# The last MLP pass of a decoder step takes the seven-product form of the passes before it

### What does this kernel compute?

```python
hmid = rmsnorm(x, p['norm_mlp']) @ p['w_up']          # 1024 -> 4096
x = x + jnp.square(jax.nn.relu(hmid)) @ p['w_down']   # 4096 -> 1024
...
y_prompt = rmsnorm(hp, norm_final)
y_sample = rmsnorm(hs, norm_final)
```

### Which lines change?

The fourth pass takes the path of the other three: the loop of weight loads runs one pass further, and TensorE, VectorE and ScalarE call the same functions for pass 3, outside their loops, without the look-ahead to a next pass. The eight ordinary tiles and their helpers go. The transposes of features 0 to 511 now stand behind products 8 and 9 and write the slot banks (`fin_bank`); those of features 512 to 1023 stand behind the last product and write the aux banks, chunks 0 and 1 after the read of product 12, chunks 2 and 3 after that of product 13; those of the sample tokens come last. The token output, the sample output and the norm row move to the region of the normalised activations (R_2), since the old places now hold hidden blocks. (`ring_slot`, `quad_bank`, `product` and `up_tile` are not changed.)

```diff
--- before.py
+++ after.py
@@ -76,7 +76,7 @@
 FF_CHUNKS = D_FF // D
 CHUNK_STEPS = 22
 T_LAST = T_MLP + CHUNK_STEPS * (FF_CHUNKS - 1)
-T_END = T_LAST + 16
+T_END = T_LAST + CHUNK_STEPS
 UP_SPLIT = (0, 1, 2, 3, 4, 6, 8, 9)
 QUAD_SPLIT = (5, 7, 10, 11, 12, 13, 14, 15, 16, 17, 18, 19, 20, 21)
 QUAD_SUMS = {0: (0, "S4"), 2: (7, "S1"), 3: (7, "S2"), 5: (7, "S3"), 6: (7, "S4")}
@@ -187,8 +187,8 @@
         pool_rows = at("pool_rows", [NS * PBUF, D], R_1 + 12288)
         mem_hi = at("mem_hi", [P, KT, MEM], R_4, R32)
         mem_lo = at("mem_lo", [P, KT, MEM], R_4 + 8192, R32)
-        y_tok = at("y_tok", [P, NCH, D], R_4)
-        gain_row = at("gain_row", [P, D], R_4 + SZ + 8192)
+        y_tok = at("y_tok", [P, NCH, D], R_2)
+        gain_row = at("gain_row", [P, D], R_2 + 16384)
         g = R_4 + SZ
         cbuf = [at(f"cbuf{k}", [P, TAPS - 1 + TT], g + 2112 * k) for k in range(2)]
         hbuf = [at(f"hbuf{k}", [P, SEQ], g + 4224 + 2048 * k) for k in range(2)]
@@ -211,7 +211,7 @@
         bc_cols = at("bc_cols", [P, 8, 2 * NS], g + 13440)
         mem_tok = at("mem_tok", [P, 2, D], g)
         k_tok = at("k_tok", [P, 2, D], g + 8192)
-        ys_tok = at("ys_tok", [NS, D], g)
+        ys_tok = at("ys_tok", [NS, D], R_2 + 20480)
         vT = at("vT", [P, KT, MEM], g)
         cache = [at(f"cache{k}", [P, 2, D], R_1 + 8192 * k) for k in range(CR)]
         sq = [at(f"sq{k}", [P, TT], R_4N + 2080 * k) for k in range(2)]
@@ -481,6 +481,9 @@
                 return aux[:, 0:2, :]
             return slot[0] if q == 0 else aux[:, 2:4, :]
 
+        def fin_bank(c):
+            return slot[c // 2][:, c % 2, :]
+
         def two_units(t):
             return t.rearrange("p (u k) m -> p u k m", u=2)
 
@@ -582,7 +585,7 @@
             load_up(2, 0, T_MLP + 2)
             load_up(3, 0, T_MLP + 4)
             load_second_quad(0)
-            with sp.Fori(1, FF_CHUNKS - 1) as i:
+            with sp.Fori(1, FF_CHUNKS) as i:
                 sp.wait_ge(lo_ready, T_MLP - CHUNK_STEPS + 15 + i * CHUNK_STEPS)
                 load_raw_quad(i)
                 load_up(0, 0, T_MLP, i)
@@ -590,12 +593,6 @@
                 load_up(2, 0, T_MLP + 2, i)
                 load_up(3, 0, T_MLP + 4, i)
                 load_second_quad(i)
-            for u in range(4):
-                load_up(u, FF_CHUNKS - 1, T_LAST + (0, 0, 2, 4)[u])
-            for u in range(4):
-                m = (u + 1) % 2
-                sp.wait_ge(lo_ready, T_LAST + 6 + 2 * u)
-                sp.dma_start(w_raw[:, m], down[:, FF_CHUNKS - 1, :, u * UW:(u + 1) * UW]).then_inc(raw_landed[m], 16)
             for c in range(NCH):
                 sp.wait_ge(fin_ev, c + 1)
                 sp.dma_start(o["y_prompt"][0, c * P:(c + 1) * P, :], y_tok[:, c, :]).then_inc(out_y, 16)
@@ -775,7 +772,7 @@
             pool.wait_ge(vt_ev, 4)
             pool.dma_start(o["memv_prompt"][0, 0].rearrange("(m p) h d -> p m (h d)", p=P), v_tok[:]).then_inc(out_kv, 16)
             add_squares(24)
-            pool.wait_ge(gemm_done, T_LAST)
+            pool.wait_ge(gemm_done, T_LAST + 8)
             pool.dma_start(gain_row[:], a["norm_final"].rearrange("(o d) -> o d", o=1).to_broadcast([P, D])).then_inc(gain_in, 16)
             pool.wait_ge(out_y, 16 * (NCH + 1))
             pool.wait_ge(out_kv, 32)
@@ -1194,31 +1191,15 @@
                     else:
                         split_hi_up(act, n - 10, i, 1)
 
-            def last_up(k):
-                act.wait_ge(gemm_done, T_LAST + k + 1)
-                split_hi_last(k + 2)
-                act.wait_ge(evacuated[k % 2], uses(T_LAST + k) + 2)
-                nc.scalar.activation(rt[k % 2][:], rt[k % 2][:], ACT.Square).then_inc(ff_sq, 1)
-                act.wait_ge(ff_sq, 8 * (FF_CHUNKS - 1) + k + 1)
-                nc.scalar.activation(c_hi[:, k, :], rt[k % 2][:], ACT.Copy).then_inc(ff_hi, 1)
-
-            def split_hi_last(k):
-                if k >= 8:
-                    act.wait_ge(gemm_done, T_LAST + k - 1)
-                split_hi_up(act, k, 0, FF_CHUNKS - 1)
-
             for k in range(8):
-                last_up(k)
-            for k in range(4):
-                split_hi_last(k + 10)
+                ff_up(k, FF_CHUNKS - 1)
+            for n in range(10):
+                act.wait_ge(gemm_done, T_LAST + 8 + n + 1)
+                split_hi_quad(act, n + 4, FF_CHUNKS - 1)
             for c in range(NCH):
                 act.wait_ge(fin_mm, c + 1)
-                nc.scalar.activation(fin_junk[:, c, :], aux[:, c, :], ACT.Square, accum_out=stats[:, c:c + 1])
-                nc.scalar.activation(y_tok[:, c, 0:512], aux[:, c, :], ACT.Copy).then_inc(fin_copy, 1)
-                if c == 1:
-                    split_hi_last(14)
-                if c == 3:
-                    split_hi_last(15)
+                nc.scalar.activation(fin_junk[:, c, :], fin_bank(c), ACT.Square, accum_out=stats[:, c:c + 1])
+                nc.scalar.activation(y_tok[:, c, 0:512], fin_bank(c), ACT.Copy).then_inc(fin_copy, 1)
             for c in range(NCH):
                 act.wait_ge(fin_mm, NCH + c + 1)
                 ins = nc.scalar.activation(fin_junk[:, 4 + c, :], aux[:, c, :], ACT.Square, accum_out=stats[:, 4 + c:5 + c])
@@ -1817,7 +1798,7 @@
                 tiles = x[:, 4 * q + row:4 * q + row + 3:2, half * HALF:(half + 1) * HALF]
                 nc.vector.tensor_tensor(tiles, bank[:, :, 0:HALF], tiles, ALU.add).then_inc(quad_read, 1)
 
-            def quad_step(n, i):
+            def quad_step(n, i, final=False):
                 q, j = n // 7, n % 7
                 dve.wait_ge(gemm_done, T_MLP + 8 + n + 1 + i * CHUNK_STEPS)
                 bank = quad_bank(n)
@@ -1828,7 +1809,7 @@
                     weight_sum(*QUAD_SUMS[n], i)
                 if n < 10:
                     split_lo_quad(dve, n + 4, i)
-                if n >= 12:
+                if n >= 12 and not final:
                     split_lo_up(dve, T_MLP + CHUNK_STEPS + n - 12, n - 12, i)
 
             with dve.Fori(0, FF_CHUNKS - 1) as i:
@@ -1839,15 +1820,9 @@
                     quad_step(n, i)
                 chain.end(FF_CHUNKS - 1)
             for k in range(8):
-                relu_scaled(T_LAST, k)
-                split_lo_up(dve, T_LAST + k + 2, k + 2)
-                dve.wait_ge(ff_hi, 20 * (FF_CHUNKS - 1) + k + 1)
-                hidden_lo(c_lo[:, k, :], c_hi[:, k, :], rt[k % 2][:]).then_inc(ff_lo, 1)
-            for k in range(8):
-                if k < 6:
-                    split_lo_up(dve, T_LAST + k + 10, k + 10)
-                dve.wait_ge(gemm_done, T_LAST + 8 + k + 1)
-                nc.vector.tensor_tensor(halves(x[:, k, :]), in_slot(k % 2), halves(x[:, k, :]), ALU.add).then_inc(evacuated[k % 2], 1)
+                ff_up(k, FF_CHUNKS - 1)
+            for n in range(14):
+                quad_step(n, FF_CHUNKS - 1, True)
 
             dve.wait_ge(fin_sq, 1)
             nc.vector.tensor_tensor(stats[:, 12:16], stats[:, 0:4], stats[:, 4:8], ALU.add).then_inc(fin_sum, 1)
@@ -2421,53 +2396,47 @@
                 up_tile(k)
             for n in range(14):
                 product(n)
-            with pe.Fori(1, FF_CHUNKS - 1) as i:
+            def up_pass(i):
                 for k in range(8):
                     if k < 2:
                         pe.wait_ge(quad_read, (7, 9)[k] - 14 + i * 14)
                     up_tile(k, i)
+
+            def later_product(n, i):
+                if n == 3:
+                    pe.wait_ge(quad_read, -1 + i * 14)
+                product(n, i)
+
+            with pe.Fori(1, FF_CHUNKS - 1) as i:
+                up_pass(i)
                 for n in range(14):
-                    if n == 3:
-                        pe.wait_ge(quad_read, -1 + i * 14)
-                    product(n, i)
-            for k in range(8):
-                if k < 2:
-                    pe.wait_ge(quad_read, (7, 9)[k] + 14 * (FF_CHUNKS - 2))
-                up_tile(k, 0, T_LAST)
-            n0 = 16 * (FF_CHUNKS - 1)
-            def turn_x(c, k):
-                return nc.tensor.transpose(aux[:, c, k % 4 * P:(k % 4 + 1) * P], x[:, k, c * P:(c + 1) * P], ident[:])
+                    later_product(n, i)
+            up_pass(FF_CHUNKS - 1)
+            before = 14 * (FF_CHUNKS - 1)
+            def turn_x(bank, c, k):
+                return nc.tensor.transpose(bank[:, k % 4 * P:(k % 4 + 1) * P], x[:, k, c * P:(c + 1) * P], ident[:])
 
             def turn_xs(k):
                 return nc.tensor.transpose(slot[0][0:NS, k // 4, k % 4 * P:(k % 4 + 1) * P], x[:, k, SEQ:TT], ident[:])
 
+            for n in range(14):
+                later_product(n, FF_CHUNKS - 1)
+                if n in (8, 9):
+                    pe.wait_ge(quad_read, before + (7, 9)[n - 8])
+                    for c in (2 * n - 16, 2 * n - 15):
+                        for k in range(4):
+                            last = turn_x(fin_bank(c), c, k)
+                        last.then_inc(fin_mm, 1)
+            for c in range(NCH):
```

(34 more changed lines are left out.)

### What does the profiler show before the change?

One profiled execution on the slowest core, in us unless ns is written; L12 is line 12 of the kernel. 1 busy time (PEld: TensorE's weight loads), 2 busy tenths in 40 slices (PEclk: granted clock), 3 DMA queues, 4 the chain that ended last, 5 costly groups with the idle time before them and its releaser, 6 DMA issues.

```text
span 1217.4 us, 23170 instructions
## 1 busy us (share of the span) xinstructions
PE 1181.8 (97%) x9550; PEld 1139.7 (94%) x9550; DVE 794.5 (65%) x1271; ACT 537.9 (44%) x954; POOL 224.6 (18%) x223
## 2 busy tenths in 40 slices
PE   7999999999999999899999999999999999999995
PEld 6999999999889999899999998589999999999995
DVE  5777885577888978944445356335885895894423
ACT  5444544544555778522244235434542542543321
POOL 4000007455112376600010036001000000000000
PEclk9999999999999999999999999999999999999998
DMA  7423234334342977343326359614233323304221
GB/s 241 129 69 103 70 94 144 110 103 116 98 146 82 286 210 229 100 145 100 106 103 243 104 178 342 242 36 151 93 101 108 102 73 104 103 0 156 70 70 71
DMA packets 146089, 156.12 MB, mean 128 GB/s; under 512 B 6954, under 2 KB 135150, under 8 KB 145693
## 3 DMA queue, kind: packets, MB, share of 16 engines
q1 hardware_dynamic: 118864, 126.89, 32.2%
q10 hardware_dynamic: 24976, 17.22, 4.9%
q0 software_dynamic: 2160, 10.74, 2.4%
HBM read 138.74 MB, written 16.75 MB: 128 GB/s over the span
## 4 chain that ended last, share of the span: by engine, by line
PE 91%; DVE 5%; ACT 1%; issue 1%; DMA 1%; POOL 0%; SPq 0%; DVEq 0%; ACTq 0%
PE slot L439 50%; PE slot L2381 15%; PE aux L2412 6%; PE slot L2412 3%; PE slot L2217 3%; PE aux L2012 2%; PE aux L2004 1%; PE aux L2277 1%; PE aux L2003 1%; DMA w_raw<-in_w_in 1%; PE slot L2325 1%; PE aux L1944 1%; PE aux L2078 1%; PE slot L2183 1%; PE slot L2334 1%
## 5 line engine op out<-in xcount | busy, mean ns | idle before, releaser
L439 PE MATMUL slot<-a_hi,w_hi 128*128 128x260 f32 x1392 | 292.3, 291 | 0.0
L439 PE MATMUL slot<-a_hi,w_lo 128*128 128x260 f32 x1392 | 280.0, 283 | 0.0
L439 PE MATMUL slot<-a_lo,w_hi 128*128 128x260 f32 x1392 | 279.3, 282 | 0.0
L417 ACT ACTIVATE w_hi<-w_raw 128x1024 fp32r<-128x1024 f32 x124 | 131.1, 1057 | 260.0 <-PE slot L439 223.1
L424 DVE TENSOR_TENSOR w_lo<-w_raw,w_hi 128x1024 fp32r<-128x1024 f32 x95 | 119.2, 1255 | 180.4 <-ACT w_hi L417 180.4
L439 PEld LDWEIGHTS slot<-a_hi,w_hi 128*128 128x128 f32 x1392 | 215.5, 189 | 8.8 <-issue 8.3
L439 PEld LDWEIGHTS slot<-a_lo,w_hi 128*128 128x128 f32 x1392 | 214.2, 188 | 0.0
L439 PEld LDWEIGHTS slot<-a_hi,w_lo 128*128 128x128 f32 x1392 | 214.2, 188 | 0.0
L2381 PE MATMUL slot<-b_hi,w_hi 128*128 128x260 f32 x512 | 103.2, 283 | 0.0
L2381 PE MATMUL slot<-b_hi,w_lo 128*128 128x260 f32 x512 | 103.2, 283 | 0.0
L2381 PE MATMUL slot<-b_lo,w_hi 128*128 128x260 f32 x512 | 103.0, 283 | 0.0
(11 more groups left out here) (454 smaller groups left out, 2479.2 us busy)
## 6 DMA issues: line engine op xcount, KB each, us to landing
w_raw<-in_w_in SPq DMA_DIRECT2D x32, 1024.0 KB, 5.8
w_raw<-in_w_up SPq DMA_DIRECT2D x16, 1024.0 KB, 5.4
w_raw<-in_w_down SPq DMA_DIRECT2D x10, 1024.0 KB, 5.0
sring<-in_state_ssm SPq DMA_DIRECT2D x16, 512.0 KB, 4.7
out_ssm_sample<-sring ACTq DMA_DIRECT2D x16, 512.0 KB, 5.5
w_raw<-in_w_ssd_proj SPq DMA_DIRECT2D x8, 1024.0 KB, 5.0
cache<-in_cache_mem_k SPq DMA_DIRECT2D x8, 1024.0 KB, 8.9
cache<-in_cache_mem_v SPq DMA_DIRECT2D x8, 1024.0 KB, 7.9
```

Source lines behind the costliest of these rows:

```text
L417: nc.scalar.activation(w_hi[:, t % 2], w_raw[:, t // 2 % 2, :, t % 2 * P:t % 2 * P + P], ACT.Copy).then_inc(hi_ready, 1)
L439: last = nc.tensor.matmul(slot[t % 2][:, h, 0:HALF], w[:, t % 2, k, :], act[:, k, h * HALF:(h + 1) * HALF], start=(start and k == 0 and n ...
```

### What were the times without the change?

| what | value |
|---|---|
| median of 3 runs | 1218.69 us (1217.83 to 1219.64) |
| profiled execution: its time, and the span of its trace | 1219.09 us, 1217.4 us |
| TensorE busy | 1181.8 us, 97% of the span |
| VectorE busy | 794.5 us, 65% |
| ScalarE busy | 537.9 us, 44% |
| granted TensorE clock, mean of the span | 0.994 |
| share of TensorE in the chain that ended last | 91% |

### Faster or slower?

The kernel now needs 0.58% less time.

The kernel takes 1211.25 us with the change (median of 9 runs, 1210.35 to 1215.70) against 1218.69 us without (median of 9, 1217.83 to 1219.90): ratio 0.9942, 95% interval [0.9933, 0.9951], or 6.0 to 8.2 us less.

What follows compares the result with a forecast made beforehand. Where the change acts, TensorE was taken to bound the kernel. Down stage 6.1 us plus tail 0.9 us gave 7.0 us gained, shaded slightly for switches, hence 1212.0 us, between 1210.8 and 1214.0.

Steps and rivals of the forecast that it cites:

- The up tiles: Last pass's up phase: stays at 46.12 us despite VectorE's and ScalarE's larger seven-product preparation, ending at 1153.14.
- Down stage: Last pass, behind the up tiles: fourteen products and sixteen transposes end at 1195.80 in place of 1201.89, 6.1 us gained.
- Tail: Behind the last product: squares end near 2.9 us after it instead of 3.77, 0.9 us more gained.
- A shade of 0.3 us: Last pass: the summed gain of 7.0 us shaded slightly for four more switches between products and transposes.
- Counter-case: Last pass's products: VectorE some 0.5 us later per product gives back 7 us, about 1219 us; no separate chance given.

Runs made afterwards that it cites:

- second execution: The changed kernel run again unedited, beside the kernel before on the experiments' chip: 1211.46 us, ratio 0.9945 [0.9929, 0.9962].

### Why was the prediction right?

It forecast 1212.0 us, 6.7 less than before; 7.4 less was measured in the first comparison, 6.4 in a second one (1211.46 against 1217.89 us), and 6.9 in the trace behind the start of the last up tiles, in two executions alike. The half microsecond on either side lies within the scatter of the stretch ahead of the last pass (the same up tiles start 1105.7 to 1108.8 us into the traces), and is no merit or fault of the forecast. **The main cause is 48 matmuls fewer on the engine that has next to no idle time there**: with 48 matmuls put back into the last pass (two of its products computed twice) the down stage, from the end of the up tiles to the end of the products, went from 42.62 to 48.38 us, and the kernel from 1211.46 to 1217.34 us: 5.9 of the 6.4 us gained in that comparison.

- *The up tiles would not take longer, though VectorE and ScalarE do more beside them.* Right: 46.13 us, before 46.12. The price had been read from the pass before, which already did that work behind TensorE.
- *Down stage: 40.91 us for fourteen products, as in the pass before, plus 1.75 us for sixteen transposes, against 48.75.* Right: 42.62 us measured, 42.66 forecast. By parts the gain is 5.77 us of matmuls (an eighth of the 46.13 us that 384 take), plus 0.87 us, since 24 transposes stood ahead of the end of the last tile and 16 stand ahead of the end of the last product, less about 0.5 us that come with TensorE's wait for VectorE at the second product (0.61 us between two matmuls in place of 0.12), which the ordinary tiles did not have: 6.13 us in the trace.
- *Tail 0.9 us shorter, because only two of four chunks wait for VectorE's last read.* Right that the early turn of two chunks is the gain, and close in size: ScalarE's squares end 2.92 us behind the products (2.9 forecast, 3.77 before); 0.79 us arrive at the end, since VectorE takes over from ScalarE 0.06 us later than before. With all four chunks made to wait, the tail grew by 1.06 us and the kernel took 1212.67 us, against 1211.46. But the forecast took the 2.9 us from the wait for that last read, two chunks' turns and two squares; in the trace the chain runs over the first chunk's turn and all four squares in a row (1198.06 to 1200.50). The first trace of the changed kernel, where the products end at 1197.58:

```profile
1197.32 0.90 PEld L2417 LDWEIGHTS aux<-ident,x 128*128 128x128 f32 x8
1198.44 0.85 PEld L2417 LDWEIGHTS aux<-ident,x 128*128 128x128 f32 x8 [0.23 <-DVE x L1799]
1199.21 0.60 ACT L1205 ACTIVATE fin_junk<-aux 128x512 bf16<-128x512 f32 x1
```

The load for the first chunk's turn starts at 1197.32 and its square at 1198.06, 0.74 us later. The load that waits for the read starts at 1198.44, so the third chunk was ready near 1199.18 (an estimate from that 0.74 us), just ahead of its square at 1199.21. The two paths tie within 0.1 us, which the forecast had not worked out: that its path gave the right size is in part luck.

- *A shade of 0.3 us for four more switches between products and transposes.* Not needed: each group of eight transposes takes 0.87 us among the products, the rate of the older row of sixteen (1.75 us).
- *Counter-case: a read of VectorE ends only 0.28 us before the product that needs it (product 6, counted from 0), and half a microsecond of delay per product would give all back.* The dependence exists, its price was too high, and the delay went the other way. In straight-line code VectorE ran its steps somewhat sooner than in the loop, which left 0.82 us at the same place. And nine spare VectorE operations, 0.61 us each and 5.5 us together, made the kernel 2.35 us longer (1213.81 against 1211.46 us), because a read may lag until a later product needs the bank or the sum: what counts is the lag gathered up to each such product, less the time to spare there, not the sum of all delays.

The share of busy time would not have shown the gain: TensorE stands at 97% and its weight loads at 94% before and after. The Trainium skill (Perfetto Trace Analysis, Identifying the Most-Contended Engine) calls matmul busy share a poor measure of how close a kernel is to its limit and offers the arithmetic done against the peak and the share of the weight loads instead. No run here tests how close this kernel is to that limit; what the traces show is that neither share moved when 48 matmuls went, so that the count of instructions (9550 to 9502) is what tells of them.

### What carries over to other kernels?

Where one engine has no idle time, count the instructions that a change takes from it and multiply by the spacing that the trace shows; an earlier stage of the same kernel that already does the work in the new form gives the price with its bubbles. Then look at what the work behind the last product waits for: transposing early the two chunks that do not depend on VectorE's last read took another 0.8 us here. For the helper engine, compare when each of its results is ready with when it is needed; these margins (0.82 us at one product, 2.2 us at a later one), not its busy share, say when more work on it begins to cost time.

### What did the runs show that was not expected?

The same VectorE steps run closer together in the unrolled last pass than in the loop. First the loop's pass (kernel before), then the unrolled one (changed kernel, second execution): the read of product 0, a sum of weight blocks, the low part behind it, and for the second also the read of product 4 (the loop's starts at 1082.99).

```profile
1071.20 0.69 DVE L1818 TENSOR_TENSOR x<-slot,x 128x520 f32<-128x520 f32 x1
1071.92 1.22 DVE L1776 TENSOR_TENSOR raw_quad<-raw_quad,sum 128x1024 f32<-128x1024 f32 x1
1073.27 1.23 DVE L499 TENSOR_TENSOR w_lo<-sum,w_hi 128x1024 fp32r<-128x1024 f32 x1
```

```profile
1157.60 0.69 DVE L1799 TENSOR_TENSOR x<-slot,x 128x520 f32<-128x520 f32 x1
1158.33 1.23 DVE L1757 TENSOR_TENSOR raw_quad<-raw_quad,sum 128x1024 f32<-128x1024 f32 x1
1159.59 1.23 DVE L502 TENSOR_TENSOR w_lo<-sum,w_hi 128x1024 fp32r<-128x1024 f32 x1
...
1168.86 0.69 DVE L1799 TENSOR_TENSOR x<-slot,x 128x520 f32<-128x520 f32 x1
```

From the sum to the low part it is 1.35 us in the loop and 1.26 unrolled. What costs the 0.09 us is open; in the loop's code the waits name a count that depends on the pass, in the unrolled code a constant, but no run shows that this is the cause. From the read of product 0 to that of product 4 it is 11.79 us in the loop (1082.99 - 1071.20) and 11.26 unrolled (1168.86 - 1157.60); the loop's pass of the changed kernel itself, in the same execution, takes 11.80, so it is no difference between two kernels. The latter read ends at 1169.55, and product 6, which waits for it, starts at 1170.37: 0.82 us to spare, in place of 0.28.
